# Squares of k and q folded to 32 rows a map before their sums, both in one tile of 1088 columns

### Which function is being tuned?

```python
aq, ak, av, mq, mk, mv, mo, mi, mf = split_in(xn @ p['w_in'])
q = rms_norm(aq.reshape(B, L, ATT_HEADS, 2, ATT_DQK), p['q_norm_w'])   # over 64 values: 2 maps a head
k = rms_norm(ak.reshape(B, L, ATT_HEADS, 2, ATT_DQK), p['k_norm_w'])
...
a = p[:, :, 0] - lam * p[:, :, 1]          # differential attention, 8 heads
...
qk_c, conv_new = causal_conv(jnp.concatenate([mq, mk], axis=-1), conv_buf, p['conv_w'], p['conv_b'])
...                                        # mLSTM, 8 heads
x = x + jnp.concatenate([att, ml], axis=-1) @ p['w_out']
x = x + jnp.square(jax.nn.relu(hn @ p['w_up'])) @ p['w_down']
```

### What does the change do?

The four squarings on ScalarE now take 32 rows and 1088 columns each: k and q lie side by side in `kq_raw`, and group g of 32 rows goes to rows 0 to 31 (map 0) or 32 to 63 (map 1) of `tmps[:, 0:2]` (even g) or `tmps[:, 2:4]` (odd g). VectorE calls `fold` on the two: a sum, a rounding and a difference of 64 rows by 1088 columns take the place of the two differences of 128x544. Rows of `pair` are then 32 sums of pairs of squares a map, high parts in rows 0 to 63 and low parts in 64 to 127, so `blk_r` is one where the groups of 32 rows are both even or both odd, and four matmuls make the sums. Since `tmps[:, 2:4]` is also where the exponentials go, ScalarE waits for `qk_pair_ready` before the first of them. On VectorE the fold stands between the two convolutions. GpSimd sets the zeros of `blk_r` in four instructions instead of two.

```diff
@@ consts (GpSimd)
-                const(nc.gpsimd.memset(blk_r[0:64, 64:128].bitcast(f32), 0.0))
-                const(nc.gpsimd.memset(blk_r[64:128, 0:64].bitcast(f32), 0.0))
+                for g in range(4):
+                    other = slice(64 - 64 * (g % 2), 128 - 64 * (g % 2))
+                    const(nc.gpsimd.memset(blk_r[32 * g:32 * g + 32, other].bitcast(f32), 0.0))
@@ ms_qk (TensorE)
-                        pe.wait_ge(qk_sq_lo, (p + 1).v)
-                        sum_rows(blk_r[:], (k_sq_hi, sq_lo[:, 0, :]), 0)
-                        sum_rows(blk_r[:], (q_sq_hi, sq_lo[:, 1, :]), 2).then_inc(qk_ms_done, 1)
+                        pe.wait_ge(qk_pair_ready, (p + 1).v)
+                        sum_rows(blk_r[:], (kq_pair[:, 0, :],), 0)
+                        sum_rows(blk_r[:], (kq_pair[:, 1, :],), 2).then_inc(qk_ms_done, 1)
@@ s0 (ScalarE)
-                        for src, whole, high in ((k_raw, tmp[0], k_sq_hi), (q_raw, tmp[1], q_sq_hi)):
-                            nc.scalar.activation(whole[:], src[:], ACT.Square)
-                            last = nc.scalar.activation(high, src[:], ACT.Square)
+                        for g in range(4):
+                            rows = slice(32 * (g // 2), 32 * (g // 2) + 32)
+                            whole = tmps[rows, 2 * (g % 2):2 * (g % 2) + 2, :]
+                            last = nc.scalar.activation(whole, kq_raw[32 * g:32 * g + 32], ACT.Square)
                         last.then_inc(sq_ready, 1)
-                        act.wait_ge(conv_ready, (p * 2 + 1).v)
+                        act.wait_ge(qk_pair_ready, (p + 1).v)
@@ s0 (VectorE)
                         conv(mk_u, mk_T, HEADS)
+                        dve.wait_ge(sq_ready, (p + 1).v)
+                        fold(tmps[:, 0:2, :], tmps[:, 2:4, :], kq_pair).then_inc(qk_pair_ready, 1)
                         conv(mq_u, mq_T, 0)
-                        dve.wait_ge(sq_ready, (p + 1).v)
-                        square_lo(0, k_sq_hi)
-                        square_lo(1, q_sq_hi).then_inc(qk_sq_lo, 1)
```

More of the change, by code:

```diff
@@ L88 @@
 ACT_LINKS = 6
-N_CONSTS = 19
+N_CONSTS = 21
 BETWEEN = (4, 9, 13)
@@ L92 @@
 GATE_SLOT = 3
-DVE_LINKS = 29
+DVE_LINKS = 31
 A11, A12, A21, A22 = range(4)
@@ L202, in build @@
         w_lo = sb("w_lo", [P, 4, QW], f32r)
-        with nc.sbuf_tensor("sq_lo", [P, 2, T], f32r) as sq_lo:
-            pass
         with nc.sbuf_tensor("under_v_lo", [P, 2, T], f32):
@@ L209, in build @@
                 pass
-        tmp = [sb(f"tmp{i}", [P, T]) for i in range(4)]
+        tmps = sb("tmps", [P, 4, T])
+        tmp = [tmps[:, i, :] for i in range(4)]
         acc = tmp[3]
@@ L277, in sa @@
                 return phase_a.enter_context(nc.sbuf_tensor(name, shape, dt))
-            k_raw, q_raw, v_T = sa("k_raw", [P, T]), sa("q_raw", [P, T]), sa("v_T", [P, T])
+            kq_raw = sa("kq_raw", [P, 2, T])
+            k_raw, q_raw = kq_raw[:, 0, :], kq_raw[:, 1, :]
+            v_T = sa("v_T", [P, T])
             mk_u, mq_u = sa("mk_u", [P, UW]), sa("mq_u", [P, UW])
@@ L298, in build @@
             q_lo = big_r[:, 1, 0:2 * SEQ].rearrange("p (m t) -> p m t", m=2)
-            k_sq_hi, q_sq_hi, sq_pair = (big_r[:, i, 0:T] for i in (1, 2, 0))
+            kq_pair, sq_pair = big_r[:, 1:3, 0:T], big_r[:, 0, 0:T]
             low, high = slice(0, 64), slice(64, 128)
@@ L337, in build @@
             qk_hi, qk_lo, q_lo_cleared = sem("qk_hi"), sem("qk_lo"), sem("q_lo_cleared")
-            qk_sq_lo, h_pair_ready, att_pair_ready = sem("qk_sq_lo"), sem("h_pair_ready"), sem("att_pair_ready")
+            qk_pair_ready, h_pair_ready, att_pair_ready = sem("qk_pair_ready"), sem("h_pair_ready"), sem("att_pair_ready")
             sq_ready, conv_ready, conv_exp = sem("sq_ready"), sem("conv_ready"), sem("conv_exp")
@@ L1697, in s0 @@
                         conv(mk_u, mk_T, HEADS)
+                        dve.wait_ge(sq_ready, (p + 1).v)
+                        fold(tmps[:, 0:2, :], tmps[:, 2:4, :], kq_pair).then_inc(qk_pair_ready, 1)
                         conv(mq_u, mq_T, 0)
-                        dve.wait_ge(sq_ready, (p + 1).v)
-                        square_lo(0, k_sq_hi)
-                        square_lo(1, q_sq_hi).then_inc(qk_sq_lo, 1)
-                    def square_lo(i, high):
-                        return nc.vector.tensor_tensor(sq_lo[:, i, :], tmp[i][:], high.bitcast(f32), ALU.subtract)
                     def fold(whole, other, pair):
```

### Where does the old version spend its time?

The page is one execution under the profiler, slowest core; times in us unless marked ns, Lnnn a source line. Parts: engine busy times, 40 slices in busy tenths (PEclk is TensorE's granted clock), DMA queues, the critical chain, the costliest instruction groups (busy, mean ns, idle before and its releaser), DMA issues.

```text
span 2386.0 us, 48647 instructions
## 1 busy us (share of the span) xinstructions
PE 2375.6 (100%) x18938; PEld 2365.0 (99%) x18938; DVE 1799.3 (75%) x2646; ACT 1100.9 (46%) x1748; POOL 299.3 (13%) x392
## 2 busy tenths in 40 slices
PE   8999999999999999999999999999999999999999
PEld 8999999999999999999999999999999999999999
DVE  7476676766767775498788888778988888888887
ACT  5345353554535453364444444444544444444443
POOL 0000000000000100012221222222211110011110
PEclk9999999999999999999999999999999999999999
DMA  5333323333332524424444444434856655666654
GB/s 185 114 92 114 103 87 104 93 104 91 105 111 83 174 83 127 138 104 155 143 140 146 146 146 155 147 137 152 295 167 174 173 162 171 173 183 176 176 164 122
DMA packets 116115, 334.77 MB, mean 140 GB/s; under 512 B 13048, under 2 KB 20856, under 8 KB 116000
## 3 DMA queue, kind: packets, MB, share of 16 engines
q1 hardware_dynamic: 88352, 222.14, 29.0%
q0 software_dynamic: 26208, 106.60, 15.4%
q10 hardware_dynamic: 1440, 4.47, 0.5%
HBM read 274.07 MB, written 59.09 MB: 140 GB/s over the span
## 4 chain that ended last, share of the span: by engine, by line
PE 96%; DVE 2%; issue 1%; DMA 0%; ACT 0%; SPq 0%; DVEq 0%; ACTq 0%
PE psum L938 53%; PE psum L695 35%; PE psum L857 1%; PE psum L720 1%; PE psum L977 1%; PE psum L985 1%; PE psum L981 1%; DVE forms_lo L1948 1%; PE psum L826 1%; PE psum L781 1%; PE psum L797 0%; PE psum L735 0%; PE psum L754 0%; PE psum L752 0%; PE psum L770 0%
## 5 line engine op out<-in xcount | busy, mean ns | idle before, releaser
L695 PE MATMUL psum<-act_tiles,w_hi 128*128 128x272 f32 x4544 | 757.7, 289 | 0.0
L938 PE MATMUL psum<-forms_hi,wp_lo 128*128 128x272 f32 x3416 | 711.4, 288 | 0.0
L938 PE MATMUL psum<-forms_hi,wp_hi 128*128 128x272 f32 x3416 | 709.0, 287 | 0.8 <-DVE wp_lo L1934 0.8
L938 PE MATMUL psum<-forms_lo,wp_hi 128*128 128x272 f32 x3416 | 709.8, 287 | 0.0
L695 PEld LDWEIGHTS psum<-act_tiles,w_hi 128*128 128x128 f32 x4544 | 643.1, 188 | 2.8 <-issue 0.2
L938 PEld LDWEIGHTS psum<-forms_lo,wp_hi 128*128 128x128 f32 x3416 | 541.6, 189 | 0.0
L938 PEld LDWEIGHTS psum<-forms_hi,wp_hi 128*128 128x128 f32 x3416 | 537.4, 188 | 1.2 <-DVE wp_lo L1934 1.2
L938 PEld LDWEIGHTS psum<-forms_hi,wp_lo 128*128 128x128 f32 x3416 | 535.3, 188 | 0.0
L695 PE MATMUL psum<-act_tiles,w_lo 128*128 128x272 f32 x2272 | 468.8, 288 | 0.0
L1322 ACT ACTIVATE wp_hi<-ws 128x1024 fp32r<-128x1024 f32 x244 | 259.1, 1062 | 437.3 <-PE psum L938 230.1
L1934 DVE TENSOR_TENSOR wp_lo<-ws,wp_hi 128x1024 fp32r<-128x1024 f32 x244 | 304.2, 1247 | 112.1 <-ACT wp_hi L1322 107.8
(11 more groups left out here) (353 smaller groups left out, 2271.3 us busy)
## 6 DMA issues: line engine op xcount, KB each, us to landing
wa<-in_wpairs SPq DMA_DIRECT2D x248, 512.0 KB, 3.8
w_raw<-in_wstream SPq DMA_DIRECT2D x291, 256.0 KB, 2.7
hidden_forms<-hid POOLq DMA_DIRECT2D x32, 952.0 KB, 4.0
hid<-hidden_forms POOLq DMA_DIRECT2D x31, 952.0 KB, 8.5
out_yT<-cbuf POOLq DMA_DIRECT2D x62, 272.0 KB, 5.7
form_raw<-hidden_forms SPq DMA_DIRECT2D x7, 1088.0 KB, 7.3
res<-in_xT POOLq DMA_DIRECT2D x16, 272.0 KB, 3.8
kc_sb<-in_kcT POOLq DMA_DIRECT2D x8, 512.0 KB, 4.1
```

Of the source, the lines that this page charges most:

```text
L695: last = nc.tensor.matmul(out[0:m, half, :], w[:, w_slot, col:col + m], x[:, half * HB:(half + 1) * HB], start=start and n_ == 0, stop=sto ...
L938: return nc.tensor.matmul(BANKS[i], weights[:, w, s], form[:, k, :], start=STARTS[i] and k == 0 and n_ == 0, stop=k == HALF - 1 and n_ == ...
```

### How fast was the old version?

| | us |
|---|---|
| median of 3 runs | 2388.07 (2386.93 to 2388.47) |
| the profiled execution, its time | 2387.57 |
| its span, first to last instruction | 2386.0 |

### Did it help?

The kernel now needs 1.3% more time.

The changed kernel takes 2419.61 us (median of 4 runs, 2418.07 to 2420.22) against 2387.80 of the kernel before (4 runs): a ratio of 1.0132, 95% interval 1.012 to 1.0144. It is 32 us slower, where 27.7 were forecast (2415.5 us), inside the range of 2404 to 2427.

A forecast was written before the change was run, and what follows sets the result against it. TensorE was taken to bound the kernel, busy 2375.6 of 2386.0 us. Seven heads losing 3.49 us and the last 3.41 add 27.8 to the profiled 2387.57; with the median 0.5 higher, 2415.5 us, range 2404 to 2427.

The forecast's parts named there:

- The mechanism: In each head, late squares and the fold start mq's convolution 3.73 us later; the delay passes through ScalarE and VectorE to TensorE.
- three places: TensorE waits at the next unit's first low part, `to_tokens` and `scores(0)`: 1.1, 1.0 and 1.8 us more a head.
- The fold: On VectorE ahead of mq's convolution: sum 1.28, rounding 0.75, difference 1.28 us, 3.38 us with gaps.
- The sum: Whole kernel: seven heads lose 3.49 us and the last 3.41, 27.8 us in all.
- the cover: At `scores(0)`, how long `v_lo` was ready before TensorE's load needed it: 0.24 us a head, 0.32 in the last.
- The overlap that I took from the earlier trace rows: ScalarE's squares: each next one starts 0.10 us before the previous ends, so four end at 108.56 us.
- the lower bound of the delay: Least lateness of mq's convolution on VectorE, given as 3.4 us, with 5.0 as the upper bound.
- not slower: Rival: VectorE's idle time between fold and `v_lo` absorbs the delay, so TensorE's saving shows: 2383.5 us; chance 0.07.
- if nothing else changes: Condition on TensorE's saving: four fewer matmuls of 0.126 us in each of eight heads, 4.0 us.
- my 1.03: ScalarE's squares of 1088 columns: 1.03 us from start to start, each lasting 1.13 us.
- Work by elements: Rival: cost follows elements, not columns; fold 1.9 us, a head loses 1.7, 2401 us; chance 0.07, shared with partly absorbed delay.
- The clock: Rival: waits let TensorE's clock fall from 2.4 to 1.2 GHz, giving 2430 us or more; chance 0.04.

The follow-up runs named there:

- the extra sums: Five unused 128x544 VectorE sums put between the convolutions of mk and mq in the kernel before: 2417.24 us; with one such sum, 2392.37 us.
- the early folds: Changed sums with four matmuls, but squares and folds made earlier, beside mv and mo of the same head: 2390.76 us, ratio 1.0013 to the kernel before.

### Why was the prediction right?

**The mechanism** was right at each step: the squares hold VectorE up, the fold stands ahead of mq, the exponentials and the next high part follow it, and TensorE meets the delay at three places, with 1.1, 1.0 and 1.8 us of wait forecast and 1.2, 0.8 and 1.7 found on its matmuls (1.4, 1.0 and 1.9 on its loads). A delay alone, put into the kernel before, costs as much for its length as the change does (3.64 us a head for 3.80), and the saved matmuls taken back cost nothing.

**The fold** was 1.28, 0.72 and 1.28 us for 1.28, 0.75 and 1.28. So the rounding kept its double pace on the strided output.

**The sum** was 27.8 us on a span that grew by 32.4. A head was forecast at 3.49 and lost 3.90; the heads are 105.8 us apart, not 105.4. Four terms make the difference of 0.41: the squares took 4.47 instead of 4.22 us, since they don't overlap (+0.25); mq's first multiplication began 0.04 after the fold's end and not 0.08 before it (+0.12); the rounding (-0.03); and the cover was 0.17 and not 0.24 (+0.07), as a weight load that has waited starts 0.12 after what it waited for (134.12 to 134.24 us) and not 0.05. Eight heads make 3.3 us of that. The other 1.3 us lie outside the heads: the first head begins 0.24 later, and from the last head's scores to the end it takes 1.0 us longer, of which 0.8 are TensorE's waits for `wp_lo` in the output projection (1.6 us against 0.8 in the earlier trace rows). The profiled executions of all the other kernels are 0.3 to 1.8 us longer there too and wait 1.1 to 2.3 us for `wp_lo`, whatever their change, so I count it to no cause; it stays open.

The largest of these terms could have been read from the kernel before. There ScalarE splits k and q in pairs of 64 rows: the second of a pair, on the same rows, starts 0.09 to 0.10 us before the first ends (122.00 and 122.54 us at 0.63), and the next pair, 64 rows further, 0.01 us after (123.17 behind 122.54 + 0.61). The overlap that I took from the earlier trace rows was one of equal rows, and the squares of the change go from rows to other rows.

**Two slips in the working.** By its own rows the lower bound of the delay is 108.3 + 0.03 + 3.2 - 0.08 - 108.16 = 3.3, not 3.4. And the rival "not slower" was priced at 2383.5, the 4.0 us of saving in full, for a `v_lo` at its old time. With a cover of 0.24, four matmuls less can give only 0.24 us a head there, 1.9 in all; the measured cover of 0.17 gave 0.18 a head. For the same reason the 4.0 us that TensorE saves would not have come even "if nothing else changes".

**The rule of the Trainium skill** on ScalarE (page "ScalarE: Activation LUTs", section "Rules for kernel authors", about 0.3 us an ACTIVATE whose bias is a pointer operand, and 0.83 ns an element) gives an estimate of 1.20 us for each square. The prediction left its condition out: the squares are given no bias tile, as the logarithms are (`eps_col` in their rows). Measured are durations of 1.10 to 1.11 us and 1.11 to 1.13 from start to start, less than the estimate and more than my 1.03.

**The rivals.** Work by elements: a fold of 64 rows costs by its columns, 1.28 us for 1088, and squares of 32 rows as well. The nearest comparison on VectorE is 0.72 us for a sum of 64 rows by 544 columns and 0.72 for one of 128 rows by 544 (the extra sums above). Idle time that takes the delay up: none, even for a delay of 0.76 us. The clock: 1.00 throughout, with three waits a head of up to 1.9 us.

**What I got wrong behind the prediction** was my first expectation of the early folds, 4.0 us less, the same slip again. The prediction's own working had the number that forbids it, the cover at the scores: of a saving on TensorE only that much (0.24 us by the prediction, 0.17 as measured) can be had as long as `v_lo` comes at its old time.

### What carries over to other kernels?

An engine that never waits is not an engine with room in front of it: before an edit shortens its work or lengthens that of a feeder, read at each of its semaphores how long the awaited instruction had been done, since the smallest of these covers bounds both what a saving can give and what a delay is forgiven. A second result tile that shares its space with a later step's target puts the two in series; where the inputs are ready long before, make the work there, not at the place that needs it. And count a row-wise fold by its columns: half the rows are no cheaper.

### What did the runs show of the hardware?

Two ScalarE instructions one behind the other, with no wait between them, overlapped by 0.09 to 0.10 us where they read and wrote the same rows, and not where the rows changed, in the kinds looked at here: squares of 32x1088 from rows 0, 32, 64, 96 start 1.11 to 1.13 us apart, and 1.00 to 1.02 apart where the rows are the same. The narrower ones of 32x544, with changing rows, are 0.67 apart at a duration of 0.66, where the kernel before has 0.55 for 128x544 of 0.64. Its splits of 64x512 are 0.54 apart on the same rows and 0.62 apart where the rows move by 64, in all eight heads.

On VectorE the fold's last instruction writes rows 64 to 127, and the multiplication behind it, rows 0 to 127 and without a wait on it, began 0.04 us after its end, where such instructions of full height begin 0.08 before (105.08 us, behind a low part that ends at 105.16 in the kernel before). The Trainium skill, page "VectorE: DVE Perf Modes", section "Two Vector instructions with no wait between them", gives a model that holds an instruction back until all earlier ones have finished when its output starts in another group of 32 rows than the last one. The trace agrees with it (112.44 to 112.48 us).
